# First gate products of FFN1 interleaved, two squares moved to VectorE, and the first transfers reordered

## The diff under test

The first two gate products of half A (two times 16 matmuls of one tile) go row by row side by side, into two banks. Squares 14 and 15 of half A are computed on VectorE into a buffer of their own. GpSimd issues the first weight tile once three quarters of half A have landed, and tile 4 once the first quarter of half B has. The constants `vecs` are issued from ScalarE's queue, no longer at the head of SyncE's.

```diff
+        def first_gates(s):
+            lo = HE if s == "f1" else 0
+            t, wt = weight((s, "g", 0))
+            uses = [(s, "gate", A, fl) for fl in range(2)]
+            at_bank = [bank(use) for use in uses]
+            for k in range(NDC):
+                e.wait_ge(xn_ok, at(xn_ok, (s, A, k)))
+                for fl in range(2):
+                    ins = e.matmul(ps[:, at_bank[fl], lo:], wt[:, k, fl * 128:(fl + 1) * 128], xr(s, A, k)[:, lo:],
+                                   start=(k == 0), stop=(k == NDC - 1), skip_group_check=True)
+                    if k == NDC - 1:
+                        ins.then_inc(mm_ok, ev(mm_ok, uses[fl], [("w", t)]))
...
+                    if s == "f1" and (x, j) == (A, 0):
+                        first_gates(s)
                     for fl in range(2):
                         f = 2 * j + fl
                         for kind in ("gate", "up"):
+                            if s == "f1" and (x, j) == (A, 0) and kind == "gate":
+                                continue
...
+        e.dma_start(out=vecs[:, :, :], in_=vecs_d.rearrange("p (v k) -> p v k", k=NDC)).then_inc(vecs_ld, 16)
         for dc in range(NDC):
             if dc % 4 == 0:
                 e.wait_ge(x_ld[A][dc // 4], 16)
-            square("f1", A, dc)
+            if dc < 14:
+                square("f1", A, dc)
         std("f1", A)
...
         for q in range(4):
             e.wait_ge(x_ld[A][q], 16)
+        for dc in (14, 15):
+            e.tensor_tensor(sq_end[:, dc - 14, :], hl[:, A, dc, :], hl[:, A, dc, :], ALU.mult).then_inc(
+                sqd_ok, ev(sqd_ok, dc))
         recip("f1", A)
...
-        e.wait_ge(x_ld[A][3], 16)
+        e.wait_ge(x_ld[A][2], 16)
         for t, (name, j) in enumerate(order):
...
             if t == 4:
-                e.wait_ge(x_ld[B][1], 16)
+                e.wait_ge(x_ld[B][0], 16)
...
     def sp_prog(e):
-        e.dma_start(out=vecs[:, :, :], in_=vecs_d.rearrange("p (v k) -> p v k", k=NDC)).then_inc(vecs_ld, 16)
         for q in range(4):
             e.dma_start(out=hl[:, A, 4 * q:4 * q + 4, :], in_=xTv[:, 4 * q:4 * q + 4, 0:TN]).then_inc(x_ld[A][q], 16)
```

More of the change, by code:

```diff
@@ L371, in build_nc @@
     wx_top = [hb[:, 28672 + i * 1024:29696 + i * 1024] for i in range(4)]
+    sq_end = wx[0].rearrange("p (k n) -> p k n", n=TN)
     wsum_u = [w.rearrange("p (k n) -> p k n", n=128) for w in wx_low + wx_top[2:4]] + wsum[4:]
@@ L392, in build_nc @@
     vecs_ld = sem("vecs_ld")
+    sqd_ok = sem("sqd_ok")
     xh_ld = sem("xh_ld")
@@ L612, in stat_x @@
             for dc in range(NDC):
-                e.wait_ge(sq_ok, at(sq_ok, ("f1", x, dc)))
-                ins = e.matmul(ps[:, 6 + x, :], onesD[:, :], sq[:, sqs.where.get(("f1", x, dc), 0), :], start=(dc == 0),
+                late = x == A and dc >= 14
+                if late:
+                    e.wait_ge(sqd_ok, at(sqd_ok, dc))
+                else:
+                    e.wait_ge(sq_ok, at(sq_ok, ("f1", x, dc)))
+                ins = e.matmul(ps[:, 6 + x, :], onesD[:, :],
+                               sq_end[:, dc - 14, :] if late else sq[:, sqs.where.get(("f1", x, dc), 0), :], start=(dc == 0),
                                stop=(dc == NDC - 1), skip_group_check=True)
```

## What the kernel has to compute

```python
def rmsnorm(x, g):
    xf = x.astype(jnp.float32)
    y = xf * lax.rsqrt(jnp.mean(xf * xf, axis=-1, keepdims=True) + EPS)
    return (y * g.astype(jnp.float32)).astype(x.dtype)

def swiglu(x, w_gate, w_up, w_down):
    return (jax.nn.silu(x @ w_gate) * (x @ w_up)) @ w_down

h = h + 0.5 * swiglu(rmsnorm(h, ffn1_norm[i]), ffn1_w_gate[i], ffn1_w_up[i], ffn1_w_down[i])   # FFN1
# then two gated mixers, an output projection, FFN2, a gated input embedding, a final rmsnorm
```

## Baseline

| what | before |
|---|---|
| time, median of 3 runs | 2900.96 us (2899.57 to 3275.88) |
| the profiled execution's own time | 2900.31 us |
| its span, slowest core | 2898.8 us (cores 2887.1 to 2898.8) |
| PE busy | 2823.6 us, 97% |
| VectorE (DVE) busy | 1887.8 us, 65% |
| ScalarE (ACT) busy | 584.0 us, 20% |
| chain that ended last | PE 89%, DVE 5%, DMA 3%, issue 2%, ACT 1% |

### One profiled run, no edit

The page is one execution under the profiler, slowest core; times in us unless marked ns, Lnnn a source line. Parts: engine busy times, 40 slices in busy tenths (PEclk is TensorE's granted clock), DMA queues, the critical chain, the costliest instruction groups (busy, mean ns, idle before and its releaser), DMA issues.

```text
span 2898.8 us, 48375 instructions; the slowest of 8 cores (2887.1 to 2898.8 us)
## 1 busy us (share of the span) xinstructions
PE 2823.6 (97%) x16345; PEld 1336.3 (46%) x16345; DVE 1887.8 (65%) x2949; ACT 584.0 (20%) x965; POOL 379.4 (13%) x453
## 2 busy tenths in 40 slices
PE   6999999999999989999999999999999999999997
PEld 2455555455544444444444444444444444444445
DVE  2577566756646288666788879266766676665467
ACT  3111111111112210222234310111111111111233
POOL 0000100010022000111100005320011001101420
PEclk9999999999999999999999999999999999999998
DMA  9488954498477253776768799855469546955633
GB/s 202 77 148 155 158 106 86 89 158 155 77 200 160 44 110 65 157 163 153 177 159 208 194 243 243 219 131 99 87 117 161 100 88 116 158 119 142 130 62 117
DMA packets 105646, 400.82 MB, mean 138 GB/s; under 512 B 13888, under 2 KB 22208, under 8 KB 74048
## 3 DMA queue, kind: packets, MB, share of 16 engines
q0 software_dynamic: 40880, 257.71, 51.4%
q1 hardware_dynamic: 51344, 120.92, 12.9%
q10 hardware_dynamic: 13184, 19.11, 2.4%
HBM read 518.60 MB, written 94.37 MB: 211 GB/s over the span
## 4 chain that ended last, share of the span: by engine, by line
PE 89%; DVE 5%; DMA 3%; issue 2%; ACT 1%; DVEq 0%; POOL 0%; SPq 0%; POOLq 0%; ACTq 0%
PE ps L669 32%; PE ps L876 20%; PE ps L599 14%; PE ps L724 13%; PE ps L790 4%; PE ps L950 4%; PE ps L903 2%; DMA ring<-f1u 2%; DMA low<-xT 1%; DVE low L1455 0%; DVE h L1455 0%; DVE tmp L2132 0%; DVE h L2213 0%; PE ps L844 0%; DVE ring L1560 0%
## 5 line engine op out<-in xcount | busy, mean ns | idle before, releaser
L669 PE MATMUL ps<-low,ring 128*128 128x512 bf16 x1920 | 418.1, 379 | 1.1 <-DVE h L1483 1.1
L669 PE MATMUL ps<-h,ring 128*128 128x496 bf16 x1824 | 388.1, 372 | 0.0
L876 PE MATMUL ps<-low,ring 128*128 128x512 bf16 x1344 | 306.2, 380 | 6.8 <-DVE tmp L2146 6.6
L876 PE MATMUL ps<-h,ring 128*128 128x512 bf16 x1344 | 303.1, 380 | 2.9 <-DVE tmp L2146 1.9
L669 PEld LDWEIGHTS ps<-low,ring 128*128 128x128 bf16 x1920 | 187.8, 98 | 227.9 <-issue 1.6
L669 PEld LDWEIGHTS ps<-h,ring 128*128 128x128 bf16 x1824 | 177.1, 98 | 198.9 <-issue 0.3
L599 PE MATMUL ps<-h,ring 128*128 128x496 bf16 (+2 forms) x1024 | 204.4, 356 | 12.9 <-DVE h L1455 9.3
L876 PEld LDWEIGHTS ps<-low,ring 128*128 128x128 bf16 x1344 | 129.1, 98 | 168.6 <-issue 20.8
L876 PEld LDWEIGHTS ps<-h,ring 128*128 128x128 bf16 x1344 | 130.7, 98 | 163.6 <-issue 9.2
L1732 DVE SCALAR_TENSOR_TENSOR tmp<-ps,tmp 128x496 f32<-128x496 f32 (+1 forms) x128 | 84.2, 679 | 122.1 <-PE ps L724 120.5
L2298 POOL TENSOR_TENSOR rs<-rs,sq 128x512 f32<-128x512 f32 x105 | 127.1, 1210 | 195.3 <-ACT sq L1035 191.3
(11 more groups left out here) (274 smaller groups left out, 3653.0 us busy)
## 6 DMA issues: line engine op xcount, KB each, us to landing
ring<-win POOLq DMA_DIRECT2D x48, 1024.0 KB, 12.4
ring<-f1g POOLq DMA_DIRECT2D x22, 1024.0 KB, 13.3
ring<-f1u POOLq DMA_DIRECT2D x22, 1024.0 KB, 10.3
ring<-f2g POOLq DMA_DIRECT2D x22, 1024.0 KB, 12.3
ring<-f2u POOLq DMA_DIRECT2D x22, 1024.0 KB, 8.5
ring<-f1d POOLq DMA_DIRECT2D x16, 1024.0 KB, 11.8
hsp<-h POOLq DMA_DIRECT2D x32, 512.0 KB, 15.1
hsp<-low POOLq DMA_DIRECT2D x32, 512.0 KB, 14.0
```

The costliest lines, as they stand in the source:

```text
L669: ins = e.matmul(ps[:, b, lo:], w[:, k, :], xo[:, k, lo:], start=(k == 0 and m in (4, 3, 1, 6)), stop=(k == 7), skip_group_check=True)
L876: ins = e.matmul(ps[:, b, :], w[:, k, :], xo[:, k, :], start=(k == 0 and m in (4, 3, 1, 6)), stop=(k == 7), skip_group_check=True)
```

## Measured

About level: a run takes 0.17% more time than it did.

| what | before | after |
|---|---|---|
| time, median (20 runs each) | 2901.14 us | 2905.82 us |
| after over before, fast runs | | 1.0017, 95% interval 1.001 to 1.0023 |
| the profiled execution's span, slowest core | 2898.8 us | 2903.8 us (cores 2895.6 to 2903.8) |
| PE busy | 2823.6 us | 2826.3 us |
| VectorE busy | 1887.8 us | 1888.3 us |

The account below looks back on a forecast made before the run. Bound, where the change acts, by the transfers that fill the kernel, with PE waiting. 4.4 us lost at half B less about 1 us of overlap: 2900.3 + 3.4, about 2903.5 us; range 2896 to 2909 us.

Parts of the forecast that it names:

- the moved squares: Head, statistics of half A: two squares on VectorE end them about 1.1 us sooner.
- the 1 us that overlap was to give back: After half B's statistics: overlap may return about 1 us of the 4.4 us lost at the gate product.
- half B's last quarter lands at about 73 us: Half B: about 2.5 MB queue beside tiles 4 and 5, land last; statistics end at about 76 us.
- The 3.4 us: Net loss after half B's statistics: 4.4 us less about 1 us from overlap, added to 2900.3 us.
- a loss of 4.4 us: End of the gate product after half B's statistics: about 79.5 us, where PE passed at 75.1 us before.
- 42 GB/s beside two unhindered tiles: Transfers, 36.7 to 50.5 us: half B got 42 GB/s, some 0.6 MB, from 188 against 146 GB/s.
- The stream's gain at the head: Head: first weight tile issued a quarter earlier closes a 2.5 us gap, constants leave 0.4 us; stream some 3 us earlier.
- The interleaved gates: After half A's normalization: two gates side by side remove 16 matmuls, 3.3 us, but only lengthen PE's waits for tiles.
- The lowered clock: PE after the longer wait for half B: a lowered clock could add 2 us.

## Looking back

### Why the prediction was right, and which of its terms were off

The prediction was 2903.5 us in a range of 2896 to 2909 us, about 2.5 us above the time before (its own sum, 2900.3 + 3.4, gives 2903.7 us); measured were 2905.82 us, 4.7 us above 2901.14 us, a ratio of 1.0017 (1.001 to 1.0023). Place, mechanism and direction were right. The size at the end was forecast too small, a gain from the moved squares was foreseen that did not come, and the 1 us that overlap was to give back is not seen.

**Main cause.** Weight tiles 4 and 5 now go out behind the first quarter of half B of x and not behind its second. They take the transfer engines from the rest of half B, whose statistics stand in PE's program ahead of the next gate product. This edit alone, in the kernel before, cost 6.4 us (ratio 1.0022, 1.0011 to 1.0032). Undone in the changed kernel, with all else kept, the time fell from 1.0017 to 0.9989 (0.998 to 0.9999) of the kernel before. The head's earlier transfers alone gave 0.9989 (0.9979 to 0.9999). So the net loss is this edit's cost less that gain; the two ratios together make 1.0011, which agrees with the measured 1.0017 only within the intervals. That the place of the statistics in PE's program turns the late rows into a stall is read from the program and the waits; no run put them behind the gate product.

**The times of the mechanism.** Forecast was that half B's last quarter lands at about 73 us and its statistics end at about 76 us. The trace after has 72.96 us on the chain of its slowest core and 73.87 + 2.14 = 76.0 us; on the other cores the last quarter is squared from 69.87 us on. The products of tiles 4 and 5 were to be through 3.4 us later than before; the chain has them through at 93.46 us, against 75.06 + 15.23 = 90.29 us, 3.2 us later (core 7 after against core 2 before; in the mean of the eight cores 3.6 us). The statistics waited for the third and fourth quarters. These are PE's waits in the first 100 us, after and then before; L620 and L614 are the statistics' products, L1060 and L1035 the squares:

```profile
engine line waited for: us in total, times, longest us
PE ps L620 <- ACT sq L1060: 23.9, 6, 11.3
PE ps L614 <- ACT sq L1035: 13.3, 4, 11.1
```

Of the difference, 10.6 us, the waits for the third and fourth quarters are 6.93 and 3.14 us.

The 3.4 us were a loss of 4.4 us at the end of the gate product, less 1 us that overlap would give back. On this pair of cores the 3.2 us came about otherwise, and that they lie so near is in part luck. The last 64 of these products take 13.55 us at full clock, so PE passed the end of the gate product at about 93.46 - 13.55 = 79.9 us, 4.8 us later than in the kernel before (75.06 us). That kernel then lost 1.7 us of its lead to a low clock, as its 64 products took 15.23 us. No overlap is needed for the difference.

**Where the share of half B came from.** The prediction took it from 42 GB/s beside two unhindered tiles. The DMA queues of the trace before, from 36.7 to 50.5 us, show what is behind it (packets, MB written, share of the engines' time):

```profile
q0 software_dynamic: 268, 1.94, 84.4%
q1 hardware_dynamic: 312, 0.64, 14.8%
```

q0 carries the weight tiles, q1 half B. They moved about as many packets, 268 and 312, but a weight packet writes 7.2 KB from twice as much read, and one of half B 2.1 KB. So the tiles had 84.4% of the engines' time. In the stall itself it was the same: in the trace after, from 55.5 to 67 us, tiles 4 and 5 had 218 packets and 84.8% of the time, half B 216 packets and 15.7%. "DMA: Bandwidth & Descriptors" of the Trainium skill, section "Queues, rings and completion order", says that an engine goes round robin between its queues by whole packets; by that rule, the traces agree, 268 to 312 packets before and 218 to 216 after.

**The stream's gain at the head came as forecast.** It was put at 3 us. SyncE issues half B once the second weight tile has landed. Over the eight cores this was at a mean of 35.6 us before and of 32.5 us after, 3.1 us sooner. The cores of one execution lie up to 5 us apart here (30.05 to 35.01 us after), so the slowest cores alone mislead: the tile landed at 36.72 us on core 2 before and at 34.93 us on core 7 after, only 1.8 us sooner. The kernel before with the constants on ScalarE's queue and the first tile a quarter earlier, and nothing else changed, took 0.9989 of the time (0.9979 to 0.9999), some 3.2 us less.

**The moved squares gave nothing that shows.** The prediction had the statistics of half A end 1.1 us sooner, as ScalarE has two squares less. ScalarE's root starts at 21.76 us after and started at 21.75 us before, because PE's own products set the pace:

```profile
18.89 1.29 DVE L2286 TENSOR_TENSOR Cc<-low 128x512 bf16<-128x512 f32 x2 [17.14 <-DMA low<-xT]
...
19.70 1.10 PE L620 MATMUL ps<-sq,onesD 128*128 128x512 bf16 x2 [0.45 <-ACT sq L1060]
20.61 1.06 PE L620 MATMUL ps<-Cc,onesD 128*128 128x512 bf16 x2
21.76 0.60 ACT L1069 ACTIVATE rs<-ps 128x512 f32<-128x512 f32 x1 [1.68 <-PE ps L620]
```

The last quarter of half A landed at 18.6 us before and 18.9 us after. The last square was ready at 18.89 + 1.29 = 20.18 us, and before at 18.73 + 2.19 = 20.92 us, but the last of PE's four products ended at 21.66 us before and 21.67 us after. Over the eight cores of two kernels that both have the head's earlier transfers, and tile 4 behind two quarters, the root starts at a mean of 21.6 us with the moved squares and gates and of 21.7 us without.

**The interleaved gates** ended at 37.3 us (27.40 + 9.93) and did take work out, as foreseen: PE came to the statistics of half B at 58.15 and not 61.33 us. As foreseen too, this only lengthened the waits. Two runs had the same ratio, 0.9989: the changed kernel with only tile 4's issue put back, and the kernel before with only the head's transfers changed. In the first PE comes to these statistics at 58.2 us in the mean of its cores, in the second at 61.7 us, 3.5 us later, and both are through the products of tiles 4 and 5 at nearly the same time (86.4 and 86.6 us). Their intervals (0.998 to 0.9999, 0.9979 to 0.9999) are wide enough to hide some 3 us either way, so it isn't shown that the gates and squares are worth nothing, only that no gain of theirs is seen.

**The lowered clock was hardly an extra cost.** The prediction allowed 2 us for it. Stretches of PE on the slowest core before and after (stretch, its length, PE busy, granted clock, DMA share, GB/s), first the kernel before:

```profile
66.00:70.00 4.00, 2.36 (x8) 1.00 1.05 164
70.00:76.00 6.00, 4.04 (x19) 0.96 1.03 177
76.00:80.00 4.00, 4.00 (x14) 0.63 0.40 85
```

and then the kernel after:

```profile
66.00:70.00 4.00, 1.41 (x3) 0.50 1.00 203
70.00:76.00 6.00, 2.86 (x7) 0.50 0.79 194
76.00:80.00 4.00, 4.00 (x18) 0.83 0.02 6
```

After its long wait PE was at 0.50 (1.2 GHz) from 66 to 76 us, but it had little to do then. The products began at 75.81 us, and over 76 to 80 us the clock granted was 0.83 in the mean. On the slowest core before, the low spell came later, in the middle of the products, at 76 to 80 us. There the 80 products of tiles 4 and 5 took 3.51 + 15.23 = 18.7 us of PE, and the same 80 on the slowest core after took 17.7 us. Over all eight cores this advantage is gone: they took 17.1 to 19.1 us before, mean 18.0, and 17.6 to 18.9 us after, mean 18.2. On core 7 before, whose clock stayed at 1.00, they took 17.1 us. So the low clock cost about 1.1 us after and 0.9 us before, 0.2 us more and not 2 us.

**What was not looked at.** The forecast read one core. In the kernel before, two of the eight, 1 and 4, already paid for a late last quarter: it was squared at 70.29 and 71.44 us there, and on these cores PE was last through the products of tiles 4 and 5, at 91.9 and 92.8 us, against 85.2 to 90.1 us on the other six. The kernel before stood at the edge of this stall, and the change pushed all eight over it.

**What stays open.** The moment at which PE is through these products moved by 3.6 us in the mean of the eight cores (88.8 to 92.4 us) and by 1.8 us on the latest core (92.8 to 94.6 us), while the medians of the time are 4.7 us apart. At the weight tile issued at about 136 us the mean delay is still 3.6 us; at the tile issued at 1003 to 1019 us it is 4.8 us. So the size was missed behind the stage that the forecast looked at: it carried its 3.4 us to the end unchanged, and the 1 to 3 us that came on top arose between 136 and 1019 us. No run here assigns them. Open, too, is why SyncE's four issues of half B take 11 to 13 us in every kernel with the head's two edits and 2.4 to 3.4 us in those without. Two kernels with these long issues are the fastest (0.9989), so no cost of theirs is seen, and no run separates the two edits.

### What to carry to other kernels

Where two streams share the transfer engines, an earlier issue of one can be a later arrival of the other: before moving an issue forward, list both arrivals and which of them stands first in the waiting engine's program. A place where the two come due together is the one to try first; here, in the changed kernel, behind two of four quarters gave 0.9989 of the time before, behind one 1.0017 and behind four 0.9999, where the intervals of two and four overlap. Work taken off an engine that waits for transfers, and squares taken off an engine whose consumer sets the pace, brought nothing here that could be measured. Read an arrival on all cores before calling it early or late: the cores of one execution lay up to 5 us apart. And a wait that hits two cores of eight in the kernel before is the margin to read first.

### What the runs showed of the hardware

Two queues that were both at work moved about equal numbers of packets (268 and 312 in 13.8 us before, 218 and 216 in 11.5 us after), so the time of the engines went by packet size: 84.4% to the converting weight loads, 14.8% to the plain float32 rows. Worked out from these shares over 16 engines, as an estimate, a weight packet held its engine for some 0.7 us and one of half B for 0.1 us.

On the slowest core after, PE had no product from 61.7 to 68.6 us. Its granted clock was 0.75 over 61.3 to 66 us, then 0.50 through ten microseconds of sparse statistics. Dense products began at 75.81 us; the clock was 0.67 over 76 to 78 us and 1.00 over 78 to 80 us.
